# A decoder step in one kernel: attention by pairs of heads, sample queries projected first, norm factors by logarithm and exponential

### Which function is being tuned?

```python
def rmsnorm(x, g):
    xf = x.astype(jnp.float32)
    y = xf * lax.rsqrt(jnp.mean(xf * xf, axis=-1, keepdims=True) + EPS)
    return (y * g.astype(jnp.float32)).astype(x.dtype)

def layernorm(x, g, b):
    xc = xf - jnp.mean(xf, axis=-1, keepdims=True)
    y = xc * lax.rsqrt(jnp.mean(xc * xc, axis=-1, keepdims=True) + EPS)
    return (y * g + b).astype(x.dtype)

def sb_block(q, k, v, bias, q_pos, k_pos):
    z = jnp.einsum('bqhd,bkhd->bhqk', q, k) * (SB_HEAD_DIM ** -0.5)
    z = z + bias[None, :, None, None]
    causal = (k_pos[None, :] < q_pos[:, None])[None, None]
    log_stay = jnp.where(causal, jax.nn.log_sigmoid(-z), 0.0)
    between = lax.cumsum(log_stay, axis=3, reverse=True) - log_stay
    weight = jnp.where(causal, jnp.exp(jax.nn.log_sigmoid(z) + between), 0.0)
    return jnp.einsum('bhqk,bkhd->bqhd', weight, v)
```

### What does the change do?

The sample queries are projected right after the first query tile, from eight token columns padded to 32, folded over partitions and scaled on ScalarE; ScalarE sends them to memory. VectorE's key products begin between the query tiles. TensorE makes the first pair's scores between the value projections, and afterwards scores, softplus, running sums and values go by pairs of heads, the scores in three parts with the two heads of a pair side by side, in two score buffers per pair. Each norm factor is exp(-0.5 ln(mean + eps)) on ScalarE with its table loaded ahead, in place of the square root and VectorE's reciprocal. Core of the diff:

```diff
     order.append(("q", 0, "dve"))
     norm(0)
-    order += [("q", m, "dve") for m in range(1, 4)] + [("qrow", 0, "act")]
+    order.append(("qrow", 0, "act"))
+    order += [("q", m, "dve") for m in range(1, 4)]
     order += [("k", m, "dve") for m in range(4)] + [("u", 0, "dve")] + [("krow", i, "act") for i in range(3)]
     order += [("u", m, "dve") for m in range(1, 4)] + [("srow", 0, "act"), ("urow", 0, "dve"), ("taps", 0, "dve")]
-    order += [("v", i, "act") for i in range(3)]
+    order += [("v", i, "act") for i in (0, 2, 1)]
...
-            pool.wait_ge(s_drained["act"], JOBS[("qrow", 0)][2])
-            pool.dma_start(q_rows, q_row[:, 0, :]).then_inc(s_qrow, 16)
             pool.wait_ge(s_qrow, 16)
             load_query(0)
             load_query(1)
+            load_cache("k", 2)
             for b in range(6):
                 load_query(b + 2)
                 if b <= 4:
                     load_cache("k", b + 3)
-                if b == 2:
+                if b == 4:
                     load_cache("v", 0)
-                if b == 4:
-                    load_cache("v", 1)
-            load_cache("v", 3)
-            load_cache("v", 2)
+            for b in (3, 1, 4, 5):
+                load_cache("v", b)
...
+            for h in range(2):
+                later_blocks(h)
+            load_cache("v", 2)
+            for p in range(SBH // 2):
+                for h in (2 * p, 2 * p + 1):
+                    mask_weights(h)
+                for h in (2 * p + 2, 2 * p + 3):
+                    if h < SBH:
+                        later_blocks(h)
+                if not p:
+                    load_cache("v", 6)
+                    load_cache("v", 7)
...
+            def norm_factor(dst, src, rows=P):
+
+                link(nc.scalar.activation(dst, src, ACT.Ln, bias=eps[0:rows, :], scale=MULT))
+                return nc.scalar.activation(dst, dst, ACT.Exp, scale=-0.5)
+
+            def norm(i, upd, dst, squared=0):
 
                 for k in range(squared, KT):
                     h_wait(act, upd, k)
                     square(i + (i > 3), k, hT)
+                act.preload_act_table_set("natural_log_exp_and_others")
                 s = drain_wait(act, "norm", i)
-                nc.scalar.activation(rms[:].rearrange("p (a b) -> p a b", a=2), halves(s), ACT.Sqrt,
-                                     bias=eps[:], scale=MULT).then_inc(s_drained["act"], 1)
+                norm_factor(dst.rearrange("p (a b) -> p a b", a=2), halves(s)).then_inc(s_drained["act"], 1)
...
+            act.preload_act_table_set("natural_log_exp_and_others")
+            act.wait_ge(s_vgf, 1)
+            nc.scalar.activation(qpart, slot(JOBS[("qrow", 0)][0])[:, 1, :], ACT.Copy).then_inc(s_vpart, 1)
             s = drain_wait(act, "norm", 0)
-            nc.scalar.activation(two(rms[:]), halves(s), ACT.Sqrt, bias=eps[:], scale=MULT)
-            nc.scalar.activation(rtok[:, 0, 0:4], s[:, 0, HALF:HALF + 4], ACT.Sqrt, bias=eps[:], scale=MULT)
-            nc.scalar.activation(rtok[0:TS, 0, 4:5], s[0:TS, 0, HALF + 4:HALF + 5], ACT.Sqrt, bias=eps[0:TS, :], scale=MULT
+            norm_factor(two(rstd[:]), halves(s))
+            norm_factor(rtok[:, 1, 0:4], s[:, 0, HALF:HALF + 4])
+            norm_factor(rtok[0:TS, 1, 4:5], s[0:TS, 0, HALF + 4:HALF + 5], TS).then_inc(s_drained["act"], 1)
+            act.wait_ge(s_drained["act"], JOBS[("norm", 0)][2])
+            s = drain_wait(act, "qrow", 0)
+            nc.scalar.activation(q_row[:, 0, :], s[0:TS, 0, :], ACT.Copy, scale=rtok[0:TS, 1, 4:5]
                                  ).then_inc(s_drained["act"], 1)
-            copy_out("qrow", 0, q_row[:, 0, :], lambda s: s[0:TS, 0, :])
+            act.wait_ge(s_drained["act"], JOBS[("qrow", 0)][2])
+            act.dma_start(q_rows, q_row[:, 0, :]).then_inc(s_qrow, 16)
...
+            def logit_part(h, part):
+
+                if part == "a" and h >= 4:
+                    act.wait_ge(s_pv, 2 * (h // 2) - 2)
+                p, odd = h // 2, h % 2
+                act.wait_ge(s_zf, 4 * p + {"a": 1, "b": 3, "c": 4 if odd else 2}[part])
+                src = ps_flat[:, 1024 + 256 * odd:1280 + 256 * odd] if part == "c" else ps[:, odd, :]
+                first, last = {"a": (0, 512), "b": (512, 1024), "c": (1024, 1280)}[part]
+                nc.scalar.activation(logits_of(h)[:, first:last], src, ACT.Identity, bias=sbb[:, h:h + 1],
+                                     scale=DH ** -0.5).then_inc(s_zs, 1)
+
+            def first_logits(p):
+                logit_part(2 * p, "a")
+                logit_part(2 * p + 1, "a")
+                logit_part(2 * p, "c")
+
+            def last_logits(p):
+                logit_part(2 * p, "b")
+                logit_part(2 * p + 1, "b")
+                logit_part(2 * p + 1, "c")
+
+            def softplus(h):
+                eb = ex[:, h % 2, :]
+                act.wait_ge(s_ab, h + 1)
+                link(nc.scalar.activation(eb, eb, ACT.Exp))
+                nc.scalar.activation(eb, eb, ACT.Ln, bias=one[:], scale=1.0).then_inc(s_ln, 1)
...
+            first_logits(0)
+            value_rows(0, drain_wait(act, "v", 0))
+            last_logits(0)
+            act.wait_ge(s_kq, TS)
+            act.wait_ge(s_vgf, 2)
+            nc.scalar.activation(vpart, ps[:, 3, :], ACT.Copy).then_inc(s_vpart, 1)
+            softplus(0)
+            softplus(1)
+            drain_wait(act, "v", 2)
+            nc.scalar.activation(v_tok[0:TS, 4, :], ps[0:TS, 3, :], ACT.Copy, scale=rtok[0:TS, 1, 4:5]
+                                 ).then_inc(s_drained["act"], 1)
+            act.wait_ge(s_za, 1)
+            link(nc.scalar.activation(flat(zl), flat(zl), ACT.Exp))
+            nc.scalar.activation(flat(zl), flat(zl), ACT.Ln, bias=one[:], scale=1.0).then_inc(s_zw, 1)
+            drain_wait(act, "v", 1)
+            value_rows(1, ps[:, 6:8, :])
+
+            first_logits(1)
+            for p in range(SBH // 2):
+                if p < 3:
+                    last_logits(p + 1)
+                weights(2 * p)
+                if p < 3:
+                    softplus(2 * p + 2)
+                if not p:
                     act.wait_ge(s_za, 2)
                     nc.scalar.activation(flat(zz), flat(zz), ACT.Exp).then_inc(s_zw, 1)
-            weights(SBH - 1)
+                weights(2 * p + 1)
+                if p < 3:
+                    softplus(2 * p + 3)
+                if p < 2:
+                    first_logits(p + 2)
...
+                act.preload_act_table_set("natural_log_exp_and_others")
                 s = drain_wait(act, "norm", i)
-                nc.scalar.activation(rs[:, 22, 0:NRT], s[0:RT, 0, 0:NRT], ACT.Sqrt, bias=eps[0:RT, :], scale=MULT
-                                     ).then_inc(s_drained["act"], 1)
-                act.wait_ge(s_rtok, layer + 1)
+                norm_factor(rs[:, 21, 0:NRT], s[0:RT, 0, 0:NRT], RT).then_inc(s_drained["act"], 1)
+                act.wait_ge(s_drained["act"], JOBS[("norm", i)][2])
...
+                act.preload_act_table_set("natural_log_exp_and_others")
                 s = drain_wait(act, "var", 0)
-                nc.scalar.activation(two(rms[:]), halves(s), ACT.Sqrt, bias=eps[:], scale=MULT).then_inc(s_drained["act"], 1)
+                norm_factor(two(rstd[:]), halves(s)).then_inc(s_drained["act"], 1)
+                act.preload_act_table_set("silu_and_others")
...
+            for m in range(3):
                 scaled("q", m, qT[:, m, :])
-            scaled("k", 0, kT[:, 0, :])
             weigh_keys(0)
-            scaled("k", 1, kT[:, 1, :])
+            scaled("q", 3, qT[:, 3, :])
             sum_keys(0)
-            scaled("k", 2, kT[:, 2, :])
             weigh_keys(1)
             sum_keys(1)
-            scaled("k", 3, kT[:, 3, :])
+            scaled("k", 0, kT[:, 0, :])
             weigh_keys(2)
-            scaled("u", 0, up[:, 0, PAD:PAD + T])
+            scaled("k", 1, kT[:, 1, :])
             sum_keys(2)
+            scaled("k", 2, kT[:, 2, :])
             weigh_keys(3)
             sum_keys(3)
+            scaled("k", 3, kT[:, 3, :])
+            weigh_keys(4)
+            scaled("u", 0, up[:, 0, PAD:PAD + T])
+            sum_keys(4)
+            weigh_keys(5)
+            sum_keys(5)
             scaled("u", 1, up[:, 1, PAD:PAD + T])
-            weigh_keys(4)
+            weigh_keys(6)
             scaled("u", 2, up[:, 2, PAD:PAD + T])
-            sum_keys(4)
+            sum_keys(6)
             scaled("u", 3, up[:, 3, PAD:PAD + T])
             s = drain_wait(dve, "urow", 0)
             dve.wait_ge(s_upz, 2)
-            v.tensor_copy(vxs[:, :, 0:TS], xnT[:, :, TP:T]).then_inc(s_vxs, 1)
             v.tensor_copy(u_row, s[0:HIST, 0, :])
             v.tensor_copy(hist[:, :, :, 0:HIST], s[:, 1, 0:480].rearrange("p (g b r) -> p g b r", g=4, b=TS)
                           ).then_inc(s_drained["dve"], 1)
             s = drain_wait(dve, "taps", 0)
```

(204 more changed lines are left out.)

112 lines of the change are left out of this document (33 added, 79 removed).

### Where does the old version spend its time?

How to read it: one execution, slowest core, us unless ns; L and a number is a source line. 1 busy time by engine, 2 the same in 40 slices (tenths; PEclk the granted TensorE clock), 3 DMA queues, 4 the chain that set the end, 5 groups by cost and what they waited for, 6 DMA issues and landing times. The chain is left out here.

```text
span 1400.0 us, 16378 instructions
## 1 busy us (share of the span) xinstructions
PE 1305.8 (93%) x6343; PEld 1025.9 (73%) x6344; DVE 1001.8 (72%) x1019; ACT 688.0 (49%) x610; POOL 249.7 (18%) x260
## 2 busy tenths in 40 slices
PE   6999889997899999998999999999799999999897
PEld 6884444786778878887778885488578878887676
DVE  4299844226798978884865999732798888988574
ACT  3000344115578777774542001332567877876364
POOL 2031343201032322221001001020112222321000
PEclk9999899999999999999999999999999999999998
DMA  9566536208599999996543203003389999997401
GB/s 345 206 231 267 211 122 238 63 1 305 202 343 382 294 377 375 376 368 245 181 175 121 89 33 121 0 9 125 126 297 382 395 302 384 389 375 285 173 1 61
DMA packets 121717, 314.10 MB, mean 224 GB/s; under 512 B 9036, under 2 KB 9696, under 8 KB 119584
## 3 DMA queue, kind: packets, MB, share of 16 engines
q1 hardware_dynamic: 105790, 251.94, 49.9%
q0 software_dynamic: 13648, 56.56, 11.2%
q10 hardware_dynamic: 2218, 4.74, 0.9%
HBM read 304.20 MB, written 26.70 MB: 236 GB/s over the span
## 5 line engine op out<-in xcount | busy, mean ns | idle before, releaser
L1861 PE MATMUL ps<-xnT,ring 128*128 128x260 f32 x1408 | 313.5, 385 | 7.0 <-DMA ring<-in_w_in_ab 4.3
L1861 PEld LDWEIGHTS ps<-xnT,ring 128*128 128x128 f32 x1408 | 268.6, 191 | 49.8 <-DMA ring<-in_w_in_ab 4.5
L2121 PE MATMUL ps<-ring_parts,arena_parts 128*128 128x512 f32 x768 | 300.4, 391 | 0.0
L1570 DVE TENSOR_TENSOR ring_parts<-ring,arena_parts 128x2048 fp32r<-128x2048 f32 x96 | 218.9, 2289 | 35.6 <-ACT arena_parts L1053 34.4
L1570 DVE TENSOR_TENSOR ring_parts<-ring,xnT_parts 128x2048 fp32r<-128x2048 f32 x96 | 218.4, 2289 | 33.1 <-ACT xnT_parts L1053 31.9
L1053 ACT ACTIVATE xnT_parts<-ring 128x2048 fp32r<-128x2048 f32 x96 | 182.6, 1917 | 74.7 <-PE ps L2122 53.7
L1053 ACT ACTIVATE arena_parts<-ring 128x2048 fp32r<-128x2048 f32 x96 | 182.5, 1916 | 71.3 <-PE ps L2122 42.2
L2121 PEld LDWEIGHTS ps<-ring_parts,arena_parts 128*128 128x128 f32 x768 | 145.1, 189 | 29.1
L2120 PE MATMUL ps<-arena_parts 128*128 128x512 f32 x384 | 154.8, 403 | 11.0 <-DVE arena_parts L1574 4.8
L2120 PE MATMUL ps<-xnT_parts,arena_parts 128*128 128x512 f32 x384 | 152.9, 398 | 7.0 <-DVE arena_parts L1574 6.9
L2122 PE MATMUL ps<-arena_parts 128*128 128x512 f32 x384 | 151.5, 394 | 0.0
(11 more groups left out here) (339 smaller groups left out, 1653.5 us busy)
## 6 DMA issues: line engine op xcount, KB each, us to landing
ring<-in_w_gate_e SPq DMA_DIRECT2D x32, 2048.0 KB, 19.3
ring<-in_w_up_e SPq DMA_DIRECT2D x32, 2048.0 KB, 19.8
ring<-in_w_down_e SPq DMA_DIRECT2D x32, 2048.0 KB, 19.6
ring<-in_w_in_ab SPq DMA_DIRECT2D x4, 2048.0 KB, 41.5
ring<-in_w_ple_gate SPq DMA_DIRECT2D x4, 2048.0 KB, 8.5
ring<-y_rows SPq DMA_DIRECT2D x16, 512.0 KB, 7.7
ring<-in_w_in_c SPq DMA_DIRECT2D x4, 2048.0 KB, 8.9
x_rows<-arena ACTq DMA_DIRECT2D x10, 416.0 KB
```

Of the source, the lines that this page charges most:

```text
L1570: v.tensor_tensor(w_lo, w, high[hu0 % 4].bitcast(F32), ALU.subtract).then_inc(s_lo, 1)
L1861: ins = mm(s[:, half, 0:HALF], w[:, k, :], src[:, k, half * HALF:(half + 1) * HALF], start=(k == 0), stop=(k == n - 1))
L2121: mm(ps[:, bank, :], x, w_lo, start=False, stop=False)
```

### How fast was the old version?

| what | before |
|---|---|
| median of 3 runs (lowest to highest) | 1402.47 us (1396.03 to 4648.91) |
| the profiled execution's own time, and its span | 1401.76 us, 1400.0 us |
| busy: TensorE, VectorE, ScalarE, GpSimd | 1305.8, 1001.8, 688.0, 249.7 us |
| granted TensorE clock, mean of the span | 0.974 |
| same, 140 to 160 us, and each 20 us from 160 to 240 | 0.74, 0.91 |
| VectorE busy, 40 to 60 us and 120 to 140 us | 1.72 and 19.02 of 20 us |
| table loads of ScalarE, mean of one | 1.283 us |

### Faster or slower?

New time over old: 0.9843, so faster.

| what | before | after |
|---|---|---|
| median (lowest to highest), 4 runs each | 1400.42 us (1396.03 to 4648.91) | 1377.51 us (1375.48 to 1377.88) |
| ratio, 95% interval | | 0.9843 [0.9815, 0.9872] |
| span of the profiled execution | 1400.0 us | 1376.1 us |
| granted TensorE clock, mean of the span | 0.974 | 0.975 |
| keys start on VectorE | 64.99 us | 48.44 us |

The kernel became 1.6% faster. The 4648.91 us belong to one disturbed execution, which the ratio leaves out. The busy totals of the page after say little of where the time went: VectorE lost 15.5 us of work and TensorE 13.7 us.

A forecast was written before the change was run, and what follows sets the result against it. VectorE and TensorE were taken to set the order in turn around attention, TensorE mostly busy from there to the pool projection. 27 us from attention plus 5 from norms, together 32 us, gave 1370 us, range 1354 to 1390.

The forecast's parts named there:

- 27 from the attention: Attention up to the pool projection: start 13 us earlier, stretch 81 us instead of 95, ending near 233 us, 27 us earlier.
- The outcome held likeliest: Whole kernel: faster by over 2%, chance 0.6; within 2% had 0.34, slower 0.06.
- Of these 7 us I count 5: Norms: logarithm form saves about 4 us at the layer norm, 1 us at each of three others; 5 counted.
- 4 us were forecast: Layer norm: a 3.4 us reciprocal and 1.28 us table load leave its path for one more 0.7 us activation.
- Keys near 49 us, first running sum near 152 us, 13 us saved: Attention's start: query row near 36 us plus 13 us round trip; first running-sum product near 152 us instead of 165.5.
- VectorE free by 147 us: VectorE before the first running sum: samples, pooling sums, drains and first-head steps end near 147 us.
- the terms given for VectorE: VectorE from keys near 49 us: eight samples at 8.8 us, 14 us pooling sums, 12 us drains and first-head steps.
- Two heads' scores overlap, 1.9 us less per pair: TensorE in attention: scores of two heads side by side overlap like value products, some 1.9 us less per pair.
- That stretch at 81 us instead of 95 us: First running sum to pool projection: fewer scores, fewer waits and a fuller clock give 81 us instead of 95.
- the first pair's scores leave the stretch behind: TensorE: first pair's scores move amid the value projections, out of the 95 us stretch before the pool projection.
- the case that VectorE ends no earlier: Part of the contrary case: VectorE ends no earlier, TensorE idles to its lower clock; 1410 us.
- The other side, 1410 us: Contrary case: key loads or early query broadcast stall behind weight loads, pair chain adds waits; 1410 us; slower had 0.06.

### Why was the prediction right in direction and too large in size?

The main cause of the 1.6% (1400.4 to 1377.5 us) is that attention begins 12.5 us earlier, because VectorE's key products and the first pair's scores both come early, and then takes 12.9 us less up to the pool projection, of which the largest part, 5.1 us, is that the scores of two heads overlap. The first running-sum product starts at 153.0 us instead of 165.5 us, the pool projection at 234.7 us instead of 260.1 us. The rest of the kernel lost 1.5 us on balance (1139.9 to 1141.4 us from the pool projection's start to the end), and the span became 23.9 us shorter. Forecast were 32 us, 27 from the attention and 5 from the norms, and 1370 us; measured were 25.4 us in the attention, some 2 us at the norms, and 1377.5 us, inside the range of 1354 to 1390 us. The outcome held likeliest, faster by over 2%, did not come.

Point by point:

- "Of these 7 us I count 5", for the norms: this term was mis-sized, and it is the step that failed; it is some 2 us or less. With square root and reciprocal back in all norms but the first, the kernel took 1379.4 us against 1377.5 us (0.9845 and 0.9843 of before). At the layer norm 4 us were forecast by counting a 3.40 us reciprocal and a 1.28 us table load. The load ahead of the first activation was never on the path: in both kernels it runs while TensorE adds the last squares, and the activation follows it within 0.03 us. VectorE's multiply came 2.77 us sooner. The projection behind it came only 1.85 us sooner: ScalarE, which stands between the two, now waited for the load of its next table, which the reciprocal had covered before, and TensorE's own fillers ended just ahead of the projection. At the router's norm, forecast at 1 us, the trace shows 0.1 us (0.71 to 0.60 us from the first activation to VectorE's first use), and at the last norm no gain (0.68 to 0.91 us to the first output copy). The row of the reciprocal told what VectorE loses, not what the next product was waiting for besides.
- Keys near 49 us, first running sum near 152 us, 13 us saved: measured 48.4 us, 153.0 us and 12.5 us. The mechanism is right. Both early parts are needed for it. With the sample queries alone projected late again the kernel took 1394.7 us (0.9952 of before), with the first pair's scores alone put after the value projections 1392.8 us (0.9953); either way the first running sum came at 165 to 167 us, as before the change. The prediction had named both, VectorE free by 147 us and the scores done meanwhile. Some of the closeness is luck: the query's row was on its way at 33.9 us, not 36, and its trip to the keys took 14.6 us, not 13; and the terms given for VectorE add up to 145.4 us, not 147 (the first head's last step there ended at 145.3 us).
- Two heads' scores overlap, 1.9 us less per pair: 4.84 us became 3.12 us, 1.7 us less. Right. A product of 8 columns over all rows between the heads' scores, the order of the heads being the same, made the stretch from the first running sum to the pool projection 87.2 us instead of 81.8 us and the kernel 5 to 8 us slower. The Trainium skill, page "TensorE: Matmul & The Clock Gate", section "The mechanism", says that products on different row groups overlap; this agrees with 1.55 us for a group that takes 2.86 us when parted.
- That stretch at 81 us instead of 95 us, by fewer scores, fewer waits and a fuller clock: measured 81.7 us. The scores gave 6.6 us, the value products 4.4 us by the clock (0.86 granted over 228 to 240 us before, 1.00 over 153 to 216 us after), less idle time only 1.4 us. That "the first pair's scores leave the stretch behind" was a misreading: they stood ahead of it before as well, at 146.7 and 150.6 us. What left it is the first part of the second pair's scores, 1.5 us of the 6.6. How much of the 4.4 us reaches the kernel's time is open: with the pauses ahead of the value products filled in the kernel before, these fell to 2.37 us a pair and the time stayed (1.0011 [0.9988, 1.0033]).
- Left out of the sum: a price for the clock behind the attention. The pool projection took 5.2 us instead of 3.7 us, with a granted clock of 0.56 at its start where it was 1.00 before. From 216 to 237 us TensorE was busy 16.7 of 21 us and paused up to 1.8 us at a time; before, it was busy 20.2 of the 22 us from 240 to 262 us. The prediction counted the clock as a gain in the stretch, and as a loss only for the case that VectorE ends no earlier; it gave 4.4 us and took 1.5 us back. All six variants run here show this loss (5.1 to 5.4 us), the old kernel with filled pauses too. No run isolates what makes the clock fall there.
- Some 2 us between the sum (12.5 and 12.9, less 1.5, with 2 at the norms, 26 us) and the span are not put down to anything: from the pool projection to the end the eight traces take 1136.7 to 1143.3 us, though what they do there differs in the norms alone.

The other side, 1410 us by keys or an early query stuck behind the weights, didn't come: VectorE waited 1.66 us for the query.

### What carries over to other kernels?

Where two engines feed a stage in turn, ask what the stage waits for once one of them is early: here each early start alone left the stage's start where it was, and both together brought it forward by 12.5 us. Products that use half of the rows are best issued so that two of different halves stand near each other, and nothing over all rows between them. A faster step on one engine is worth the time to the next thing that its reader waits for, so read the reader's other inputs before counting the whole step: here 1.85 us of 4.

### What did the runs show of the hardware that was not expected?

- Products on different halves of the rows overlapped though another product of the first half stood between them in the program's text: 1.55 us for the group, as with the heads in turn. How they came to overlap so is open. A product of 8 columns over all rows ended the overlap (2.86 us for the group, 0.32 us of it the fence).
- Filling the pauses ahead of the value products in the kernel before brought these from 3.6 to 4.1 us down to 2.37 us and the stretch up to the pool projection from 94.6 to 91.2 us, but the pool projection itself went from 3.74 to 5.43 us, and the time didn't fall (1.0011 [0.9988, 1.0033]).
- Logarithm and exponential ran behind one table load: 1.28 us from 886.01 us, then the logarithm at 887.32 us and the exponential at 888.04 us with no load between. The Trainium skill, page "ScalarE: Activation LUTs", section "Table sets: the hidden batching unit", says that one set holds both functions; the trace agrees. Its section "What ACT_TABLE_LOAD costs" puts a switch at about 2.66 us, of which 1.38 us is a drain; the measurement here is 1.28 us and 0.03 us to the next activation, so here the drain isn't seen.
